# Rows of a weight transfer that begin at multiples of 4 KB in memory

**Trace summary.** One profiled execution on the slowest core, in us unless ns is written; L12 is line 12 of the kernel. 1 busy time (PEld: TensorE's weight loads), 2 busy tenths in 40 slices (PEclk: granted clock), 3 DMA queues, 4 the chain that ended last, 5 costly groups with the idle time before them and its releaser, 6 DMA issues.

```text
span 1300.0 us, 13151 instructions; the slowest of 8 cores (1297.1 to 1300.0 us)
## 1 busy us (share of the span) xinstructions
PE 1157.3 (89%) x5000; PEld 860.9 (66%) x5000; DVE 1038.0 (80%) x927; ACT 886.5 (68%) x913; POOL 14.7 (1%) x14
## 2 busy tenths in 40 slices
PE   4999999998999999999999999999798887877887
PEld 3677777676768777767776877666466554644555
DVE  5787878777875788888888888887788877888877
ACT  5876666666674667767676767777767666676666
POOL 0000000000000000000000000000000000000000
PEclk8999999999999999999999999999999989999899
DMA  9999999999999999999999999999999999999994
GB/s 291 334 338 341 338 343 334 343 342 341 335 339 338 338 342 341 337 340 342 341 341 338 337 342 340 342 340 338 344 343 344 339 343 343 343 343 341 344 340 172
DMA packets 44798, 435.28 MB, mean 335 GB/s; under 512 B 4976, under 2 KB 5440, under 8 KB 6848
## 3 DMA queue, kind: packets, MB, share of 16 engines
q1 hardware_dynamic: 44736, 434.45, 98.3%
HBM read 433.91 MB, written 0.52 MB: 334 GB/s over the span
## 4 chain that ended last, share of the span: by engine, by line
DMA 46%; PE 37%; DVE 8%; ACT 6%; issue 3%; SPq 0%; ACTq 0%; DVEq 0%
DMA raw<-weights 31%; PE ps L1115 18%; PE ps L1129 10%; DMA raw_late<-weights 9%; DVE w_lo L743 6%; DMA raw<-w_out 5%; ACT w_hi L533 5%; PE ps L1102 3%; PE ps L1159 2%; DVE lo_late L743 1%; PE ps L1066 1%; PE ps L1138 1%; PE ps L1282 1%; ACT tok L563 0%; PE ps L1156 0%
## 5 line engine op out<-in xcount | busy, mean ns | idle before, releaser
L743 DVE TENSOR_TENSOR w_lo<-raw,w_hi 128x1024 fp32r<-128x1024 f32 (+1 forms) x598 | 821.6, 1397 | 212.1 <-ACT w_hi L533 207.3
L533 ACT ACTIVATE w_hi<-raw 128x1024 fp32r<-128x1024 f32 (+1 forms) x598 | 686.9, 1192 | 320.9 <-DMA raw<-weights 284.8
L1115 PE MATMUL ps<-w_hi,act 128*128 128x512 f32 x896 | 308.4, 426 | 71.9 <-DVE w_lo L743 68.0
L1115 PE MATMUL ps<-w_lo,act 128*128 128x512 f32 x868 | 275.4, 398 | 0.0
L1115 PEld LDWEIGHTS ps<-w_hi,act 128*128 128x128 f32 x896 | 154.8, 191 | 150.9 <-DVE w_lo L743 105.8
L1129 PE MATMUL ps<-w_hi,act 128*128 128x512 f32 x768 | 240.8, 394 | 0.0
L1115 PEld LDWEIGHTS ps<-w_lo,act 128*128 128x128 f32 x868 | 165.6, 191 | 38.8
L1129 PEld LDWEIGHTS ps<-w_hi,act 128*128 128x128 f32 x768 | 149.6, 195 | 30.4
L743 DVE TENSOR_TENSOR lo_late<-raw_late,w_hi 128x1024 fp32r<-128x1024 f32 x113 | 132.5, 1220 | 33.4 <-ACT w_hi L533 33.3
L1129 PE MATMUL ps<-w_lo,act 128*128 128x512 f32 x384 | 151.2, 394 | 0.0
L533 ACT ACTIVATE w_hi<-raw_late 128x1024 fp32r<-128x1024 f32 x113 | 112.0, 1048 | 50.8 <-DMA raw_late<-weights 37.7
(11 more groups left out here) (174 smaller groups left out, 675.5 us busy)
## 6 DMA issues: line engine op xcount, KB each, us to landing
raw<-weights SPq DMA_DIRECT2D x192, 1280.0 KB, 19.5
raw<-weights SPq DMA_DIRECT2D x30, 2048.0 KB, 23.3
raw_late<-weights SPq DMA_DIRECT2D x20, 2048.0 KB, 23.3
raw<-weights SPq DMA_DIRECT2D x16, 1072.0 KB, 21.5
raw<-weights SPq DMA_DIRECT2D x16, 1024.0 KB, 16.8
raw<-w_out SPq DMA_DIRECT2D x8, 2048.0 KB, 23.5
raw_late<-w_out SPq DMA_DIRECT2D x6, 2048.0 KB, 23.8
x<-x_t SPq DMA_DIRECT2D x8, 512.0 KB, 20.0
```

The costliest lines, as they stand in the source:

```text
L533: a.activation(w_hi[:, hi_place(c)], raw_of(c), ACT.Copy).then_inc(hi_done, 1)
L743: v.tensor_tensor(lo_of(c), raw_of(c), up(w_hi[:, hi_place(c)]), ALU.subtract).then_inc(split_done, 1)
L1115: m = mm(ps[:, bank + n, :], st, w[:, n * BANK:(n + 1) * BANK], start=(k.first and part == 0), stop=(k.last and part == 1))
```

**Old kernel.**

| what | before |
|---|---|
| time, median of 3 runs (us) | 1303.27 (1300.17 to 1322.84) |
| profiled execution, its own time (us) | 1301.81 |
| its span on the slowest core (us) | 1300.0 |
| spans of all eight cores (us) | 1297.1 to 1300.0 |
| busy: TensorE / VectorE / ScalarE (us) | 1157.3 / 1038.0 / 886.5 |
| share of the span in which the 16 DMA engines moved the weight queue's packets | 98.3% |
| mean rate of all transfers (GB/s) | 335 |
| granted TensorE clock, mean of a core | 0.978 to 0.988 |

**Reference program.**

```python
h = rms_norm(x, norm_g)
proj = h @ w_in                       # 4096 x 19504
pool_u, pool_z, q, nsa_z, kc, vc, ks, vs, kw, vw, nsa_g, merge_g = jnp.split(proj, split_points(), axis=-1)
pool_out = pool_mixer(pool_u, pool_w, pool_scale) * jax.nn.silu(pool_z)
...
nsa_out = o * jax.nn.silu(nsa_z)      # o: three sparse attention branches, gated
gm = jax.nn.sigmoid(merge_g.reshape(B, T, N_MERGE, D_MODEL) + merge_bias)
y = gm[:, :, 0] * (pool_out @ w_pool_up) + gm[:, :, 1] * (nsa_out @ w_nsa_up)
return x + (y.astype(x.dtype) @ w_out)
```

**Change tried.** The pitch between the partition rows of a transfer is rounded up to a multiple of 1024 floats (4 KB). The host writes zeros into the gaps, and the transfer's access pattern leaves them out, so that the same bytes are read and the same places in SBUF are written. Rows of 10240 and of 8576 bytes then lie 12288 bytes apart; rows of 8192 and 16384 bytes lie as before. The array of weights becomes longer by the gaps.

```diff
 SENT_WIDTH = [sum(k.width for k in CHUNKS[FIRSTS[m]:FIRSTS[m + 1]]) for m in range(SENT)]
...
-OFFSET = np.cumsum([0] + [P * w for w in SENT_WIDTH]).tolist()
+PITCH = [-(-w // WIDTH) * WIDTH for w in SENT_WIDTH]
+OFFSET = np.cumsum([0] + [P * w for w in PITCH]).tolist()
...
     def source(m):
         rows, start = (weights, 0) if m < OUT_AT else (w_out, OFFSET[OUT_AT])
-        return rows[OFFSET[m] - start:OFFSET[m + 1] - start].rearrange("(p w) -> p w", p=P)
+        return rows[OFFSET[m] - start:OFFSET[m + 1] - start].rearrange("(p w) -> p w", p=P)[:, 0:SENT_WIDTH[m]]
...
     def sent(m, of):
-        return np.concatenate([of(k) for k in CHUNKS[FIRSTS[m]:FIRSTS[m + 1]]], axis=1).ravel()
+        rows = np.zeros((P, PITCH[m]), np.float32)
+        rows[:, 0:SENT_WIDTH[m]] = np.concatenate([of(k) for k in CHUNKS[FIRSTS[m]:FIRSTS[m + 1]]], axis=1)
+        return rows.ravel()
```

**After the run.** Run time went up by 1.0%.

The changed kernel took 1311.39 us (median of six runs) where the kernel before took 1301.72 us (also six). The ratio is 1.0102, with a 95% interval of 1.0075 to 1.0128. The change made the kernel slower by 1%, clear of the noise and inside the 2% band. The medians are over all runs, while the ratios leave out runs more than 1.5% above their kernel's fastest (1322.84 and 1325.86 us of the kernel before, and further down 1324.09 and 1327.31 us of the kernel with interleaved rows), which elsewhere go with a low granted clock on one die.

A forecast was written before the change was run, and what follows sets the result against it. The kernel was taken as bound by its weight stream nearly everywhere. A gain of 5 us from where rows begin, or nothing, led to 1300 us, 3 us less than the median before, range 1288 to 1325 us.

The forecast's parts named there:

- within 2% of before: Whole kernel: the measured time stays within 2% of the kernel before; chance 0.80.
- the stream of weights sets the time: 10240-byte stretch: every microsecond the weight stream gains or loses reaches the end, up to where TensorE binds.
- the comparison of 340 with 342 GB/s: Stretches of 10240- and 16384-byte rows: if row starts explain the difference, 269 MB take 787 us, not 792; otherwise no gain.
- strongest way to the other side: 10240-byte rows: 2 KB gaps load memory banks unevenly, costing 5% of rate, 42 us, giving 1345 us; slower by over 2%: 0.15.

The follow-up runs named there:

- interleaved rows: Against the kernel before, two successive transfers of equal row width share one piece of memory, row beside row, with no gap; 1295.08 and 1297.04 us.

**Why the prediction was wrong.**

The prediction was 1300 us against 1303 before, with no change to speak of; measured were 1311.39 us against 1301.72 in the same set of runs, a loss of 1.0% (ratio 1.0102). That the time lies in the range given, 1288 to 1325 us, and within 2% of before, as was held most likely, says little for the reasoning: the range was wide, and the kernel moved the other way than the forecast.

**That the stream of weights sets the time held.** The prediction said that what the stream gains or loses reaches the end. From 100 to 800 us, in the stretch with 10240-byte rows, the 16 DMA engines were busy for a share of 1.00 (rounded), and ScalarE's longest wait was for landed weights, 201.5 us before (core 3) and 207.2 after (core 0). What the stream lost reached the end: on one chip, the last transfer with 10240-byte rows landed at 826.6 us where the rows lay close together and at 837.0 us in the changed kernel (means over the cores), and from there both took the same time, 465.6 and 466.4 us. Those 10.4 us are nearly all of the 11.2 us between their mean spans, 1292.2 and 1303.4 us. Without the two cores of the changed kernel's trace that had a clock of 0.96 it is 9.2 of 9.9 us.

**The step that failed was the comparison of 340 with 342 GB/s, which left the gaps at no cost in the sum.** The prediction read the rate of the 10240-byte rows beside that of the 16384-byte rows as what beginning at multiples of 4 KB could bring, at most 5 us, or as nothing. But the 16384-byte rows begin at multiples of 4 KB without a gap, so they say nothing of the 2 KB gaps that the change puts between the 10240-byte rows. The sum had a gain of up to 5 us for where rows begin and nothing for the gaps; measured were no gain that shows and a loss of about 10 us for the gaps. The runs took the two apart. With the same gaps and every row begun 1 KB past a multiple of 4 KB the kernel took 1.0115 times the time before, as the changed kernel did within its interval: the boundary is worth nothing that shows, though their intervals (1.0069 to 1.0160 and 1.0062 to 1.0122) would hide the 5 us. With the gaps moved to the end of each transfer, which leaves bytes, starts of transfers and length of the array as in the changed kernel, it took 1.0011 times (0.9988 to 1.0034).

**The main cause is the gaps between the rows: with them the stream took 10.4 us longer to land the same bytes.** That it is the gaps is shown by the array as long as in the changed kernel but with the gaps behind the rows, 1.0011 times before against 1.0092. That it is memory left unread, and not distance, is the reading that fits the rest. Rows 20480 bytes apart, with the row of the next transfer between them, showed no cost: 1295.08 and 1297.04 us beside 1294.64 to 1297.17 us of the kernel before. And the cost came with gaps of every size tried, 1.0055 times for 256 bytes, 1.0092 for 2 KB, 1.0167 for 6 KB. It isn't proved, because the costly layouts differ in their pitch as well (10496, 12288, 16384 bytes), and none of these pitches was run with the gaps filled.

The prediction had unread memory as its strongest way to the other side, and priced it at 5% of the rate, 42 us. The direction was right there and the size four times too large: 10 us. The picture behind it, banks that idle in proportion to what is left out, isn't borne out, since 2.4% unread cost 0.55% and 16.7% unread cost 0.92%.

**How 2 KB gaps become 10 us is seen in part.** In two traces from one chip, between 100 and 850 us, in pieces of 50 us averaged over the cores, the rows that lie close together were read at 341.6 GB/s and those with gaps at 340.1 GB/s outside two pieces; over 650 us that is about 3 us. The two pieces that begin at 400 and 700 us lost more: 340.5 and 338.6 GB/s against 322.8 and 322.4, together about 5 us (the second loss is smaller, 327 GB/s, without the two cores at a clock of 0.96). Another 0.8 us was lost by the landing of the sixteenth transfer, before either; the rest isn't assigned. In the two pieces TensorE is at its busiest, in the first with the products of the compression weights (L1067). Core 0 of the changed kernel, with the columns PE, PEld, DVE, ACT, POOL, clock, DMA share and GB/s:

```profile
400.00:425.00 25.00, 25.00 (x173) 22.99 (x173) 13.41 (x10) 12.03 (x10) 0.00 (x0) 1.00 0.92 305
725.00:750.00 25.00, 25.00 (x124) 20.87 (x123) 21.54 (x21) 17.62 (x17) 1.01 (x1) 1.00 0.98 317
```

TensorE is busy for all 25 us at full clock and the DMA engines run dry, to a share of 0.92. The kernel before, on core 0, in the first piece:

```profile
400.00:425.00 25.00, 25.00 (x169) 22.86 (x169) 13.98 (x10) 12.04 (x10) 0.00 (x0) 1.00 0.97 331
```

With the gaps at the transfers' end and with interleaved rows the share was 1.00 and 0.98 there. TensorE was as busy in all of them, so the gaps deepen a dip that is there without them. The likely link is that a transfer, which lands in 16 parts, counts as landed only with its last part. The parts lie 8.5 us apart in place of 6.4 (means over the stretch), so more of the ring in SBUF holds weights that have come but can't be used, and less is left to carry the stream over a stretch in which TensorE sets the pace.

The records of the other traces go with this link. From 350 to 400 us, just ahead of the first piece, the parts lay 6.5 us apart with the gaps at the end, 7.8 with gaps of 256 bytes, 8.9 with interleaved rows and 11.2 in the changed kernel; from 400 to 450 us the same kernels read 340.5, 336.8, 335.5 and 322.8 GB/s. So the interleaved rows had wide parts and part of the dip there, and made it up elsewhere. No run isolates the link. A transfer's slower parts are shown; that they are what empties the queue is argued.

**TensorE's clock isn't the cause.** In one run of the changed kernel the slowest core, at 1309.0 us, had a clock of 0.987, while two cores of that run at 0.964 and 0.966 ended at 1297.8 and 1296.9 us.

**How the rates and the gaps compare with what is advised.** The Trainium skill, page "HBM Reference", section "Specifications (TRN2)", puts the share of a core at about 358 GB/s when both cores of a pair read. The traces agree that a core stays below it with all eight reading: 340 and 342 GB/s in the two stretches of the kernel before, at a DMA share of 1.00. The Trainium skill, page "DMA: Bandwidth & Descriptors", section "Latency and other measured facts", advises padding the row pitch by a few KB or laying tiles out contiguously where rows lie a large power of two apart, 512 KB and more in its measurements. No run here has such a pitch. At pitches of 10 to 16 KB the contiguous layout was the best and padding by 0.25, 2 or 6 KB cost 0.55 to 1.67%, so that here the padding half of this advice has no place.

**What stays open.** Why gaps slow the tail of packets can't be seen in these traces: they show when a packet ended, and not where in the memory it was held up. Rows at the changed kernel's pitch with something read from the gaps were not tried, nor a dense piece of memory whose rows are read in another order.

**What to carry to other kernels.**

When a stream from memory sets the time and runs at its ceiling, lay its rows without unread gaps unless a run shows that the gaps are free: rows that follow on one another, or whose gaps the next transfer fills, ran at 341 GB/s here, and rows with gaps of 2 KB at 339. A change of layout moves several things at once (boundary, distance, gap, footprint); before calling one of them harmless by a look at another stream, check that this other stream has all of them. And a loss of 0.4% in the rate over most of a stretch came to 1.3% of that stretch (10.4 of 827 us), in good part because it was larger in the two pieces where TensorE was at its busiest. Look for such pieces before you multiply a rate by a length.

**What the runs showed of the hardware.**

- With gaps of 256 bytes between rows of 10240 bytes the kernel took 0.55% longer (0.36 to 0.75%) than with rows that follow on one another, with the same bytes in the same number of packets.
- A pitch of 20480 bytes showed no cost where the neighbouring transfer read what lay between (two runs).
- The median 10240-byte packet took 385 ns in all kernels. The share of packets over 900 ns was 4.1 to 4.5% without unread gaps, 4.8 to 5.0% with gaps of 256 bytes and 2 KB, and 6.1% with gaps of 6 KB.
- The 16 parts of a 1280 KB transfer landed some 6 us apart even before any gap, more than the 3.85 us that lie between two transfers.
